# A two-layer decoder trunk on one core: a least number of weight products between attention visits in TensorE's order of work

## The diff under test

The scheduler counts the products since the last attention step on TensorE. After an attention step it looks at no further attention step once one product has been taken, until layer A has taken 2 products in a row and layer B 3, unless the next product hangs on a step that isn't scheduled yet. Steps that follow one another with no product between them are still taken. Everything else, the sizes and the number of instructions too, is as before; the emitted order changes on all engines.

```diff
+RUNS = (2, 3)
...
     turn_bank_free = 0.0
+    run = 0
     products_left = list(products)
...
     while products_left or any(waiting.values()):
         best = None
+        in_run = 0 < run < RUNS[layer] and products_left and ready(products_left[0]) is not None
         for kind, steps in waiting.items():
             if steps and (r := ready(steps[0])) is not None:
                 engine = STEPS[kind][0]
+                if engine == "PE" and in_run:
+                    continue
                 start = max(r, free[engine])
...
         (products_left if step[0] in ("proj", "wo") else waiting[step[0]]).pop(0)
+        if engine == "PE":
+            run = run + 1 if step[0] in ("proj", "wo") else 0
         free[engine] = end[step] = start + takes
```

## What the kernel has to compute

```python
# layer A (layer 0)
q, k, v = split(x @ a_w_qkv)                    # 16 heads of 64, partial rotary on q and k
o = softmax(causal(q @ k.T * 64**-0.5)) @ v
x = layer_norm(ALPHA * x + o @ a_w_o)
x = layer_norm(ALPHA * x + conv_ffn(x))
# layer B (layer 1): 8 heads, each with two maps and values 128 wide
k1, k2, v = split(x @ w_kv_shared)
q1, q2 = split(x @ b_w_q)
a = softmax(causal(q1 @ k1.T * s)) - lam * softmax(causal(q2 @ k2.T * s))
o = a @ v
o = o * rsqrt(mean(o * o) + eps) * b_subln_g * (1 - lambda_init)
x = layer_norm(ALPHA * x + o @ b_w_o)
x = layer_norm(ALPHA * x + conv_ffn(x))
```

## The kernel as it stood

| | before |
|---|---|
| time, median of 3 | 593.66 us |
| the profiled execution: its own time, its span | 593.44 us, 590.9 us |
| TensorE (PE) busy | 580.6 us, 98% |
| VectorE (DVE), ScalarE (ACT) busy | 448.5 us, 335.3 us |
| share of PE in the chain that ended last | 95% |
| granted TensorE clock | 0.997 |
| PE busy in 30:110 us (mixer A) and in 330:390 us (mixer B) | 80.0 of 80 us, 60.0 of 60 us |
| distance of two matmul starts inside a long run of products | 0.23 us |
| fills of the turn bank in layer B from 356.17 to 380.08 us, products between them | 10, 20 |

### Its profile

The page is one execution under the profiler, slowest core; times in us unless marked ns, Lnnn a source line. Parts: engine busy times, 40 slices in busy tenths (PEclk is TensorE's granted clock), DMA queues, the critical chain, the costliest instruction groups (busy, mean ns, idle before and its releaser), DMA issues.

```text
span 590.9 us, 7752 instructions
## 1 busy us (share of the span) xinstructions
PE 580.6 (98%) x2720; PEld 473.7 (80%) x2720; DVE 448.5 (76%) x813; ACT 335.3 (57%) x560; POOL 50.9 (9%) x84
## 2 busy tenths in 40 slices
PE   8999999999999999999999999999999999999995
PEld 6887777788888888888888888887888888888884
DVE  4889995886688777667879796778677888766656
ACT  4767584245566656554545678944556574555530
POOL 5300000400000000000120003132000000000003
PEclk9999999999999999999999999999999999999998
DMA  8997876456668798866456955442965889777511
GB/s 298 297 325 232 273 176 214 132 182 207 202 211 262 252 336 259 262 207 219 154 202 192 333 175 174 136 143 72 311 184 181 252 257 334 243 235 246 179 36 71
DMA packets 95665, 127.86 MB, mean 216 GB/s; under 512 B 13404, under 2 KB 73612, under 8 KB 95628
## 3 DMA queue, kind: packets, MB, share of 16 engines
q1 hardware_dynamic: 94188, 123.19, 65.3%
q0 software_dynamic: 1152, 4.19, 2.0%
q10 hardware_dynamic: 288, 0.00, 0.0%
HBM read 108.23 MB, written 1.05 MB: 185 GB/s over the span
## 4 chain that ended last, share of the span: by engine, by line
PE 95%; DVE 3%; DMA 1%; ACT 0%; issue 0%; SPq 0%; DVEq 0%
PE wide L1288 18%; PE wide L1290 17%; PE wide L1289 17%; PE score L1290 6%; PE score L1288 6%; PE score L1289 6%; PE outb L1290 3%; PE turn L1290 3%; PE outb L1288 3%; PE turn L1288 3%; PE outb L1289 3%; PE turn L1289 3%; DMA xs<-in_x 1%; DVE xT L994 1%; PE turn L1387 1%; PE outb L1413 1%
## 5 line engine op out<-in xcount | busy, mean ns | idle before, releaser
L977 DVE TENSOR_TENSOR w_lo<-raw,w_hi 128x2048 fp32r<-128x2048 f32 (+1 forms) x120 | 210.5, 1776 | 60.5 <-ACT w_hi L790 60.3
L790 ACT ACTIVATE w_hi<-raw 128x2048 fp32r<-128x2048 f32 (+1 forms) x126 | 184.2, 1488 | 92.3 <-PE wide L1290 45.5
L1288 PE MATMUL wide<-w_hi,oT_hi 128*128 128x512 f32 x240 | 95.0, 396 | 0.0
L1290 PE MATMUL wide<-w_hi,oT_lo 128*128 128x512 f32 x240 | 93.5, 390 | 0.0
L1289 PE MATMUL wide<-w_lo,oT_hi 128*128 128x512 f32 x240 | 93.5, 390 | 0.0
L1288 PE MATMUL wide<-w_hi,xT 128*128 128x512 f32 x224 | 89.9, 401 | 0.5 <-DVE xT L994 0.3
L1290 PE MATMUL wide<-w_hi,xT 128*128 128x512 f32 x224 | 87.4, 390 | 0.0
L1289 PE MATMUL wide<-w_lo,xT 128*128 128x512 f32 x224 | 87.3, 390 | 0.0
L1288 PE MATMUL score<-w_hi,xT 128*128 128x512 f32 x160 | 62.2, 389 | 0.0
L1289 PE MATMUL score<-w_lo,xT 128*128 128x512 f32 x160 | 62.2, 389 | 0.0
L1290 PE MATMUL score<-w_hi,xT 128*128 128x512 f32 x160 | 62.2, 389 | 0.0
(11 more groups left out here) (160 smaller groups left out, 837.9 us busy)
## 6 DMA issues: line engine op xcount, KB each, us to landing
raw<-in_ffn_w_in SPq DMA_DIRECT2D x88, 512.0 KB, 5.4
raw<-in_ffn_w_out SPq DMA_DIRECT2D x22, 1024.0 KB, 7.6
kT<-turned SPq DMA_DIRECT2D x104, 128.0 KB, 2.8
raw<-in_a_w_qkv SPq DMA_DIRECT2D x9, 1024.0 KB, 6.8
raw<-in_w_kv_shared SPq DMA_DIRECT2D x8, 1024.0 KB, 7.0
raw<-in_a_w_o SPq DMA_DIRECT2D x4, 1024.0 KB, 6.2
raw<-in_b_w_q SPq DMA_DIRECT2D x4, 1024.0 KB, 5.1
raw<-in_b_w_o SPq DMA_DIRECT2D x4, 1024.0 KB, 5.2
```

The lines of the kernel that those rows point to most:

```text
L790: ins = nc.scalar.activation(w_hi[c % RING][:, part], raw[c % RAW_RING][:, part], ACT.Copy)
L977: ins = nc.vector.tensor_tensor(w_lo[c % RING][:, part], raw[c % RAW_RING][:, part], w_hi[c % RING][:, part].bitcast(F32), ALU.subtract)
L1288: nc.tensor.matmul(dst, a_hi, b_hi, start=start, stop=False, skip_group_check=True)
L1290: return nc.tensor.matmul(dst, a_lo, b_hi, start=False, stop=stop, skip_group_check=True)
```

## Forecast, written ahead of the run

TensorE was taken to bound both mixers. From 593.7 us, minus 0.4 for merged visits, plus 2.5 for waiting before the last wo products, the forecast was 595.8 us, between 593.0 and 598.8.

## Measured

Slower: a run takes 1.3% more time than it did.

The kernel after takes 600.86 us (median of 4 runs, 600.51 to 601.15) against 593.39 us before in the same comparison: ratio 1.0133, 95% interval 1.0120 to 1.0145 (the quotient of these two medians, 1.0126, lies inside it). By the medians it is 7.5 us slower. The profiled execution has a span of 598.8 us against 590.9 us.

What follows compares the result with a forecast made beforehand.

Steps and rivals of the forecast that it cites:

- TensorE bounds the mixer before: Both mixers: TensorE is busy in all of 330 to 390 us, so only a visit's own cost can be won.
- merging visits wins next to nothing (0.4 us): Layer B: some 8 merged visits save 0.05 us each, layer A next to nothing; gain about 0.4 us.
- the turn bank takes one fill in a visit: Layer B's mixer: one probT or outT per visit, so 9 gaps with three products each hold 27, not 20.
- seven more products put the last probT 4.8 us later: Third to twelfth bank fill: 7 more products of 0.69 us delay the last probT by about 4.8 us.
- TensorE isn't idle meanwhile: During the chain's delay TensorE stays busy, but uses up the wo products that cover the mixer's end.
- waits 1 to 4 us (2.5 in the sum) only before the last ones: End of mixer B: TensorE waits 1 to 4 us before the last wo products; 2.5 us in the sum.
- 1.5 us of slack: Before the change: head 7's output in place near 392.5 us, 22nd wo product due near 394; estimated slack 1.5 us.
- The strongest way to the other side: Fills shift, the tail still fits its products, nothing waits, each merged visit saves 0.15 us: 592.4 us; chance of faster 0.13.

## Review

### Why the prediction was wrong

The prediction said 595.8 us, at most 598.8; the kernel takes 600.86 us. The direction held, the size did not.

**The main cause.** In mixer B, TensorE runs out of products in the middle of the mixer, because ready attention steps were held back behind products and the outputs of heads 2 and 3 come too late. The third output product needs the output of head 2, and the transpose that delivers it comes at 378.0 us, where it came at 367.9 us before. TensorE waits 0.85, 1.27 and 2.27 us, 4.4 us together, and does part of the work that follows at the lower clock level. With 17 matmuls of unused result put into the waits the clock stayed up and about 2 of the 7.5 us came back (599.03 us); the rest is the late chain. The rule in the gaps ahead of the first output product is what makes it late: with the rule among the q, k, v products alone the kernel took 601.98 us (+8.9), with the rule among the output products alone 594.58 us (+1.5).

**That TensorE bounds the mixer before, so that only what a visit costs can be won, and that merging visits wins next to nothing (0.4 us):** this held, and not even the 0.4 us was seen. The kernel with the 17 unused matmuls has a pv and an outT in one visit at full clock, 387.45 to 388.57 us, 1.12 us, less 0.23 us for the product's own first matmul 0.89. Alone, a pv takes 0.67 us and an outT 0.22 us (365.62 to 366.07 us, less 0.23, in the trace of before): the same 0.89, so for this pair the gain is 0.00 us. Layer B went from 21 visits to 14, and no kernel with fewer visits was faster than the one before; with the rule in layer A alone the ratio was 0.9999.

**That the turn bank takes one fill in a visit, so that seven more products put the last probT 4.8 us later:** it came 5.6 us later (385.64 against 380.08 us), but that the two numbers are near is luck. From the third to the twelfth fill of the bank the prediction counted 27 products in place of 20; the kernel does 18, and three of the nine gaps have none at all, because there was none that could be done. What fills the time is the 4.4 us of waits, slower matmuls and one pv more. The delay was 1.1 us at pv0 (the number behind a step is the head), 3.5 us at outT1 and 10.1 us at outT2. outT1 filled the bank when ScalarE had just gone into a weight split and VectorE had masks and a weight split ahead of its part, so the bank was free 3.7 us after the fill, where it was 1.4 us before, and two probT then went ahead of outT2. Part of this is the last scores, which had moved ahead of outT1: they took 1.5 us in front of it, and their masks stood ahead of its drain on VectorE. With the rule kept to the first two gaps outT2 was 3.7 us earlier and the loss was 1.3 us. Putting outT ahead of probT, where both could go, didn't cure it: 599.97 us, with a wait of 1.9 us in front of probT4 and 3.1 us of waits near the end. The steps of the whole chain share one bank, and in the one other order that was measured the delay was moved between them and not taken away.

**That TensorE isn't idle meanwhile, uses up the output products, and waits 1 to 4 us (2.5 in the sum) only before the last ones:** this step failed. The prediction looked only at the last output products (the 21st and 22nd), for which it counted 1.5 us of slack. It didn't ask what the third and fourth need, which wait for heads 2 and 3. The waits measured 4.4 us and stand in the middle of the mixer, from 376 to 386 us. In the changed kernel there is no wait at the end at all, since 17 products are left behind outT7 and TensorE had already lost the time. The wait that the prediction described, of the 22nd output product for head 7, was seen with the rule among the output products alone and with outT ahead of probT, and was 0.38 us in both.

**A term that was missing:** the lower clock behind the waits, about 2 us. The prediction priced a wait at its own length.

**The strongest way to the other side,** nothing waits and every merged visit saves 0.15 us: nothing of it was seen. The pair above saves 0.00 us.

Open is whether the two halves of the rule in layer B are really worse apart (8.9 and 1.5 us) than together (7.5 us): the intervals of 8.9 and 7.5 us overlap. The kernel with the q, k, v half alone has one wait more, of 0.65 us, and a longer stretch at the lower clock; what in the emitted order brings that was not isolated. How much of the loss is due to outT1's long drain, and to the scores ahead of it, was argued from the timelines and not tested: in every run that changed TensorE's order, that of ScalarE and VectorE changed with it.

### What to carry to other kernels

When independent work covers a serial chain, the question isn't how many visits the chain needs but when each piece of the covering work itself becomes ready: check the first consumer of every chain output, not the last. Merging small steps on an engine that is busy all the time wins only the switch, and here that was 0.00 us for a pair that was measured; holding ready steps back made a later step of their chain, outT2, 10 us late. And several short waits of TensorE close together can cost more than their length: here they brought the lower clock with them.

### What the runs showed of the hardware

In the changed kernel the granted clock fell at about 379.7 us, behind two waits of 0.85 and 1.27 us with 1.2 us of attention steps between them, and no longer wait had come before in this mixer. It came back to 1.00 at about 383 us and fell again at about 386.5 us, behind a wait of 2.27 us, until about 389.9 us. A single longer wait did not do it in the kernel with outT ahead of probT: behind 1.94 us the clock stayed at 1.00, and it fell only at about 394.7 us, with waits of 1.54 and 1.18 us. Matmuls of 128 x 512 with an unused result, 17 in all, kept it at 1.00 in the stretch of the changed kernel's waits; the step behind the first two waits started at 379.56 us with them and at 379.62 us without.

Slow matmuls are not all loss: of the two stretches at the lower clock, the first cost only 0.66 us, because a wait of 0.62 us for ScalarE, which shows when the clock stays up, was hidden in it.
